# Order of the first loads, the place of a token wait, and the step of the first norm's transposes in a hybrid decoder layer

## The diff under test

In the own stage, GpSimd issues token load 0, then the first squares, then loads 1 and 2, where it issued all three loads first. Weight pieces 2 to 6 are loaded by SyncE, and cast by both engines, in blocks 2 to 6 where it was blocks 0 to 4. In the last stage, VectorE waits for the x tokens of a block just ahead of the addition that reads them, where it waited at the head of the block's steps, and the transposes of the norm `pre1` and the copies out of PSUM behind them stand one step later.

```diff
         def pre1_at(t, part):
-            return 4 * t + {"square": 5, "rows": 6, "turn": 8, "turned": 9}[part]
+            return 4 * t + {"square": 5, "rows": 6, "turn": 9, "turned": 10}[part]
...
             for b in range(NOWN):                       # SyncE, own stage
-                if b + 2 < NPIECE:
-                    piece(b + 2)
+                if 2 <= b < NPIECE:
+                    piece(b)
...
-                if b + 2 < NPIECE:                      # ScalarE, and the same for VectorE
-                    cast(b + 2)
+                if 2 <= b < NPIECE:
+                    cast(b)
...
-            for b in range(3):                          # GpSimd, own stage
-                load(b)
+            load(0)
             squares(0)
+            load(1)
+            load(2)
...
                     ins.then_inc(v_tn, 1)               # VectorE, last stage, post()
+                    if kind == "post0" and t == 0:
+                        e.wait_ge(d_x2[tb % 2], 64 * (tb // 2 + tb % 2))
                     e.wait_ge(v_tn, m + 1)
                     e.tensor_tensor(out=X[:, t, :], in0=X[:, t, :], in1=Tn, op=ALU.add).then_inc(v_x, 1)

                 for _ in range(LATE if tb >= 1 else 0):
                     yield
-                if tb:
-                    e.wait_ge(d_x2[tb % 2], 64 * (tb // 2 + tb % 2))
```

## The computation

```python
h = rmsnorm(x, g_mix_pre)
fq, fk, fv, fgate, dq, dk, dv = jnp.split(h @ w_in, split_points, axis=-1)
o_fox = forgetting_attention(...)          # causal, 8 heads, decay from fgate
o_dil = dilated_attention(...)             # windows 128/512/2048, dilation 1/4/16
x = x + rmsnorm(merge(o_fox, o_dil) @ w_out, g_mix_post)     # post0
h = rmsnorm(x, g_xattn_pre)                                  # pre1
x = x + rmsnorm(memory_cross_attention(h, hm, ...), g_xattn_post)   # post1
h = rmsnorm(x, g_ffn_pre)                                    # pre3
x = x + rmsnorm((silu(h @ w_gate) * (h @ w_up)) @ w_down, g_ffn_post)
```

## Where the time went without the edit

| | |
|---|---|
| time, median of 3 | 2542.57 us (2541.78 to 2543.88) |
| the profiled execution | 2549.42 us, span 2547.6 us |
| spans of the 8 cores | 2528.7 to 2547.6 us |
| PE busy | 2231.0 us, 88% |
| ACT busy | 1587.5 us, 62% |
| DVE busy | 1102.8 us, 43% |
| POOL busy | 417.8 us, 16% |
| chain that ended last | PE 66%, issue 11%, DVE 9%, ACT 9%, DMA 3% |
| DMA busy share in 0 to 64 us, 64 to 127 us | 8 and 9 tenths, 197 and 195 GB/s |
| DMA queues in 0 to 60 us | 11.40 MB, mean 190 GB/s |
| loads by SyncE in 0 to 60 us | w x2, wkv x2, 2048 KB each |
| token loads by GpSimd in 0 to 60 us | x3, 1024 KB each, 27.3 us to landing |

### Profiler output for the unedited kernel

How to read it: one execution, slowest core, us unless ns; L and a number is a source line. 1 busy time by engine, 2 the same in 40 slices (tenths; PEclk the granted TensorE clock), 3 DMA queues, 4 the chain that set the end, 5 groups by cost and what they waited for, 6 DMA issues and landing times.

```text
span 2547.6 us, 57196 instructions; the slowest of 8 cores (2528.7 to 2547.6 us)
## 1 busy us (share of the span) xinstructions
PE 2231.0 (88%) x20500; PEld 1140.7 (45%) x20500; DVE 1102.8 (43%) x1535; ACT 1587.5 (62%) x2157; POOL 417.8 (16%) x279
## 2 busy tenths in 40 slices
PE   3899988999999998988888889888768988999996
PEld 1344444555555554544444445445434433344442
DVE  3333321334334335554555655545643453444522
ACT  2321227688888886867778778778776546456411
POOL 3451201321221221212212222120000000000000
PEclk9999989999999999989999999999978999999998
DMA  8972250143245553625414213113222343353453
GB/s 197 195 125 49 60 117 35 47 93 72 60 85 97 91 98 71 127 48 116 101 18 101 71 22 86 31 53 105 84 71 75 103 154 121 107 180 105 139 166 118
DMA packets 180509, 241.62 MB, mean 95 GB/s; under 512 B 47632, under 2 KB 127888, under 8 KB 179344
## 3 DMA queue, kind: packets, MB, share of 16 engines
q1 hardware_dynamic: 105360, 149.33, 19.2%
q0 software_dynamic: 49536, 82.35, 19.0%
q10 hardware_dynamic: 25344, 6.29, 1.2%
HBM read 261.22 MB, written 63.73 MB: 128 GB/s over the span
## 4 chain that ended last, share of the span: by engine, by line
PE 66%; issue 11%; DVE 9%; ACT 9%; DMA 3%; POOL 1%; DVEq 0%; SPq 0%; ACTq 0%; POOLq 0%
PE psall L903 10%; PE psall L1002 8%; PE psall L1090 7%; PE psall L1082 7%; PE psall L785 6%; PE psall L1900 5%; PE psall L1875 5%; PE psall L1886 4%; PE psall L792 4%; ACT arena L1195 3%; DMA DV_s<-arena 2%; PE psall L908 1%; DVE arena L2063 1%; DVE arena L1443 1%; ACT arena L1918 1%
## 5 line engine op out<-in xcount | busy, mean ns | idle before, releaser
L1195 ACT ACTIVATE arena<-psall 128x1024 bf16<-128x1024 f32 x960 | 940.9, 1023 | 258.5 <-PE psall L903 251.4
L1002 PEld LDWEIGHTS psall<-arena 128*128 128x128 bf16 x8256 | 368.3, 99 | 182.0 <-issue 31.5
L903 PE MATMUL psall<-arena 64*128 64x512 bf16 (+3 forms) x2112 | 384.3, 388 | 60.3 <-ACT arena L1195 37.9
L1002 PE MATMUL psall<-arena 128*128 128x65 bf16 x8256 | 404.8, 195 | 8.5 <-DVE arena L1675 3.8
L1082 PE MATMUL psall<-arena 128*128 128x512 bf16 x960 | 287.8, 389 | 39.1 <-DVE arena L1537 26.2
L1090 PE MATMUL psall<-arena 128*128 128x512 bf16 x960 | 286.0, 392 | 4.7 <-DVE arena L1546 4.0
L1732 POOL TENSOR_TENSOR arena<-arena 128x4096 bf16<-128x4096 bf16 x30 | 210.3, 7009 | 216.3 <-PE psall L1017 179.6
L785 PE MATMUL psall<-arena 128*128 128x512 bf16 (+1 forms) x800 | 181.6, 388 | 35.8 <-ACT arena L1116 31.9
L903 PEld LDWEIGHTS psall<-arena 64*128 64x128 bf16 x2112 | 100.4, 93 | 216.1 <-issue 187.6
L1131 ACT ACTIVATE arena<-psall,arena 128x512 bf16<-128x512 f32 x64 | 43.8, 685 | 215.9 <-PE psall L792 199.1
L1875 PE MATMUL psall<-arena 128*128 128x512 bf16 x704 | 174.1, 392 | 2.1 <-ACT arena L1928 1.4
(11 more groups left out here) (206 smaller groups left out, 2588.1 us busy)
## 6 DMA issues: line engine op xcount, KB each, us to landing
arena<-xT POOLq DMA_DIRECT2D x42, 1024.0 KB, 11.1
arena<-Wg_b SPq DMA_DIRECT2D x88, 256.0 KB, 2.7
arena<-Wu_b SPq DMA_DIRECT2D x88, 256.0 KB, 2.7
arena<-Wd_b SPq DMA_DIRECT2D x176, 128.0 KB, 2.2
CAP_s<-arena SPq DMA_DIRECT2D x56, 260.0 KB, 3.5
arena<-w SPq DMA_DIRECT2D x4, 2048.0 KB, 21.2
arena<-DV_s SPq DMA_DIRECT2D x16, 512.0 KB, 6.9
out<-arena POOLq DMA_DIRECT2D x16, 512.0 KB, 4.8
```

What stands on the lines that cost most here:

```text
L903: mm = e.matmul(S_ps[u % 2][:, 512 * hh + c0:512 * (hh + 1)], KX[s % 2][rows, hp, 128 * kt:128 * (kt + 1)], q, start=True, stop=(s >= 2))
L1002: mm = e.matmul(O_ps[:, 512 * hh + 65 * t:512 * hh + 65 * (t + 1)], PT[n % 4][:, 512 * hh + 128 * t:512 * hh + 128 * (t + 1)], VX[s % 2][: ...
L1195: e.activation(out=PT[n % 4], in_=S_ps[u % 2], func=AF.Exp).then_inc(a_exp, 1)
```

## A guess before measuring

The kernel was taken as a serial chain of three stages, bounded by TensorE's lost time at either end. Own stage 10 us and last stage 6 us: 2542.6 - 16 = 2526.5 us, range 2512 to 2538.

## Measured

The edit saved 1.2% of the run time.

The changed kernel takes 2517.32 us (median of 4 runs, 2514.61 to 2520.88) against 2542.57 us for the kernel before (median of 3, 2541.78 to 2543.88): 25 us less. Some executions of any of these kernels are slow, with the cores of a die some per cent longer at a lower granted clock (one of the kernel before took 2678.75 us), and the medians and ratios here leave them out. The ratio on record is 0.9884, with a 95% interval of 0.9842 to 0.9927; the two medians alone give 0.990, which lies inside it. So the change makes the kernel about 1% faster, and the interval excludes no change.

What follows compares the result with a forecast made beforehand.

Steps and rivals of the forecast that it cites:

- the last stage was forecast at 6 us: Last stage: the later token wait and the later transposes, less a part taken back, counted together as 6 us gained.
- the own stage was forecast at 10 us: Own stage: 9 us remaining at the second block plus 1 us for the stall ahead of 100.16 us.
- One step more, about 2 us, takes some 2 us off each of the three: Last stage: transposes one step later shorten each of three waits for normed rows, 10.4 us in all, by some 2 us.
- The later wait gives most of the 7.2 us: Last stage: moving VectorE's 24.0 us wait for x tokens regains most of the 7.2 us that TensorE felt.
- Less slack ahead of the query matmuls takes a part back: Last stage: less slack before the query matmuls loses part of the gain; no size of its own, 6 us remain.
- TensorE begins near 26 us: Own stage: TensorE starts near 26 us instead of 31.94 us, the first cast beginning near 20 us.
- that collision: Own stage: the first squares (7.01 us) overlap the first cast and slow VectorE, as the second ones did: 7.79 instead of 1.67 us.
- The values near 39 us: Own stage: the first value matmuls start near 39 us, where they started at 50.52 us.
- 9 us remain at the second block: Own stage: block 1 arrives later, near 38 us, so of 11 us gained 9 us remain at the second block.
- the stall behind a late store: Own stage: the 3.85 us stall ahead of 100.16 us moves with the weight pieces rather than goes; 1 us counted.
- The way to slower: Blocks 2 to 5: late weight pieces hold row factors and banks about 6 us in each, giving 2549 us; slower 0.04.

## Afterwards

### Why the prediction was right in direction and short in size

The main cause of the gain is one step: the first norm's transposes and the copies behind them stand one step later among the FFN's matmul groups. With that alone the last stage took 585.2 us instead of 602.2 us, 17.0 of the 23.7 us that it lost in all. With only the copies one step later it lost 13.8 us, so most of it comes from the place of the copies. (The kernel's ratio was 0.9892 with this step alone and 0.9884 with everything changed, but on different chips, so the two ratios can't be subtracted: the stages give the other parts 6 to 8 us each.) The forecast was 2526.5 us, in a range of 2512 to 2538; 2517.32 us was measured, 25 us gained instead of 16. The range held it, and nothing ran the other way. The sizes of the terms were off, and in opposite ways: the last stage was forecast at 6 us and lost 23.7 us, the own stage was forecast at 10 us and gave 6 to 8 us.

**"One step more, about 2 us, takes some 2 us off each of the three" waits of the transposes: this is the term that was mis-sized.** It was priced at 6 us less what a shorter slack would take back; it measured 17.0 us, 5.7 us for each of three blocks in the mean, of which 3.5 us are the wait itself and 2.2 us the rest. Two things were missing.

First, the wait was taken as one of TensorE for its own distance, one matmul group of 1.73 us. The profile had more to say: VectorE could not norm the rows before it had formed the product that needs a silu, and on ScalarE that silu stood behind a copy of earlier transposes (1.01 us) and a table load (1.28 us). The edit moves that copy too, to behind the silu. So the edit gave TensorE a group's work in the meantime and took the copy out of the chain, and 3.4 us of waiting were gone entirely. With only the copies moved and the transposes left in place, the wait fell from 3.38 to 1.48 us.

Second, only the idle time was counted. TensorE's granted clock fell to its lower level (1.2 instead of 2.4 GHz) after 21 of these 24 waits on the 8 cores; in the first block of the slowest core, 8 transposes took 1.01 instead of 0.61 us and the next group of 8 matmuls 3.14 instead of 1.89 us. With the copies alone moved, the 24 waits were 1.31 to 1.72 us, none was followed by slow matmuls, and the stage fell by 13.8 us, though only 5.9 us of these waits had gone on the slowest core. Some of that is chance at other waits: those for VectorE's products at the start of the second and third block, which this edit doesn't touch, were followed by slow matmuls in 13 of 16 cases before and in 10 of 16 with it. The Trainium skill, in "TensorE: Matmul & The Clock Gate", section "HAM oscillation — how this bites in real kernels", describes this: a wait lets the clock fall, and the work behind it starts slowly each time; the trace agrees for 21 of the 24 waits and not for the other 3. The slow groups stood in the profile of before (a mean of 392 ns for the gate matmuls, and 3.14 us beside 1.89 us in its timeline) and could have been added up.

**"The later wait gives most of the 7.2 us" that TensorE lost to VectorE's products: wrong cause, about right size.** VectorE stood 24.0 us for x tokens, and the 7.2 us were taken for its echo on TensorE. They are the same after the change, 7.2 us in two waits, since VectorE first finishes the four additions of the block before (until 2094.16 us in the second block; the product begins at 2094.07 us and the matmuls at 2094.90 us). The echo was another row, the output matmuls waiting for the norm's product: 6.7 us before, 2.6 us with the token wait moved alone. In the second block it was 3.36 us idle and 2.9 us of slow matmuls behind. The token wait moved alone was worth 7.2 us of the last stage, by chance the number of the wrong row.

**"Less slack ahead of the query matmuls takes a part back": nothing of it shows.** With most of 7.2 us for the token wait and 6 us for the step, the count of 6 us in all leaves some 6 us for this part, and no row was given for it. The two parts of the last stage give 17.0 and 7.2 us alone and 23.7 us together, and no wait of the query matmuls appears after.

**The own stage, forecast at 10 us: right mechanism, too large.** The change asks for the first squares ahead of the second and third token loads, so that the constants and the first weights land earlier. The scores begin 8.1 us earlier than in the kernel before, and 5.8 us earlier if one compares the mean of all kernels profiled with each order, 353.5 against 359.3 us. "TensorE begins near 26 us": it began at 30.0 us in the mean of the cores (31.8 before). The first cast began, with the last constant, at 22.1 us in the mean (23.04 us on the slowest core) instead of 20, and lay beside GpSimd's squares: 7.6 us in the mean (8.18 us) instead of 1.67 us. The forecast named that collision and gave it some 2 us too little. "The values near 39 us" came at 42.7 us, and "9 us remain at the second block" was 6.5 us. From there to block 8 another 0.6 us came, of the 1 us counted for the stall behind a late store. GpSimd's order alone gives all of it, first matmul at 29.9 us and block 8 at 169.6 instead of 176.3 us; the later weight pieces alone moved nothing beyond what the same stage varies.

**The way to slower, late pieces that hold the factors of four blocks,** had no trace in any run: with the pieces alone block 8 started at 174.9 us, not later than the 176.3 us of before. Its price was also added up wrong: 6 us in each of four blocks on top of 2526.5 us make 2550.5 us and not 2549 us.

What stays open: the cores of one execution differ by 12 to 21 us in the scores, depending on the kernel, and the slowest core gained less than the mean core, 28.3 against 30.4 us of span. No experiment was made on that, and none with the transposes moved and their copies left in place.

### What to carry to other kernels

Price a stall of TensorE with what stands behind it: compare the groups after the gap with the same groups elsewhere, and add the difference to the idle time. Where engines share one order of steps, follow a wait back through each engine's queue to the thing that came last, here a copy that nobody needed yet, ahead of a silu that everybody did. And where long operations of two engines collide, moving one can merely choose another victim: here the squares hit the first cast and no longer the second.

### What the runs showed of the hardware

- Waits of TensorE ahead of the transposes, 3.37 to 3.74 us long, were followed by matmuls at the lower clock in 21 of 24 cases, and, with the copies behind the transposes moved one step, waits of 1.31 to 1.72 us at the same place in none of 24. In the first block of the slowest core such a stall cost 5.0 us rather than 3.4. It isn't the wait's length alone: the waits of 3.57 us for VectorE's products at the start of the second block were followed by a slow group on all 8 cores in the kernel before, and on 4 of 8 with the copies moved; at the start of the third block waits of 3.64 to 3.65 us were so on 5 and on 6 of 8. Why is open.
- Beside GpSimd's squares (22.00 to 29.00 us) the first of VectorE's four casts took 6.25 us, from 23.04 to 29.29 us, and the other three 1.9 us in all:

```profile
23.04 6.25 DVE L1321 TENSOR_SCALAR arena<-arena 128x512 bf16<-128x512 f32 x1 [23.04 <-DMA arena<-gidx]
```

  It stood until the squares ended; it was not slowed evenly. The Trainium skill, "SBUF — State Buffer", section "Who interferes with whom", says that GpSimd and such a cast share a pair of ports, and that whoever comes first holds it for the whole instruction. The trace agrees in every core of both kernels: beside the squares the four casts take 6.4 to 8.4 us, apart from them 1.67 us, and up to 2.65 us where they met the squares' last microsecond.
